# Gate and up projections of a ConvFFN: blocks 4 to 23 in pairs, seven block products in place of eight

**Profiler page.** One profiled execution on the slowest core, in us unless ns is written; L12 is line 12 of the kernel. 1 busy time (PEld: TensorE's weight loads), 2 busy tenths in 40 slices (PEclk: granted clock), 3 DMA queues, 4 the chain that ended last, 5 costly groups with the idle time before them and its releaser, 6 DMA issues.

```text
span 2273.1 us, 30294 instructions
## 1 busy us (share of the span) xinstructions
PE 2148.8 (95%) x12250; PEld 1729.2 (76%) x12250; DVE 792.0 (35%) x1657; ACT 444.3 (20%) x1014; POOL 364.6 (16%) x486
## 2 busy tenths in 40 slices
PE   7999987789999999999999999787899999999997
PEld 6789875456888888888887988554588888888885
DVE  3564336652431011022346623555623201211114
ACT  2430112232211111011225111222322110100111
POOL 2001213335110000000200021233411100000002
PEclk8999996889999999999999999777999999999998
DMA  9305351342432222222230153322312222222211
GB/s 278 79 1 177 121 186 38 149 121 75 122 97 74 75 74 66 74 75 74 58 78 19 60 192 107 127 112 112 85 37 75 83 66 74 75 74 66 74 38 45
DMA packets 246634, 205.22 MB, mean 90 GB/s; under 512 B 26808, under 2 KB 232352, under 8 KB 244064
## 3 DMA queue, kind: packets, MB, share of 16 engines
q1 hardware_dynamic: 231680, 126.13, 19.6%
q0 software_dynamic: 14816, 77.15, 9.3%
HBM read 197.09 MB, written 14.48 MB: 93 GB/s over the span
## 4 chain that ended last, share of the span: by engine, by line
PE 86%; DVE 8%; ACT 2%; issue 2%; DMA 0%; POOL 0%; SPq 0%; DVEq 0%; ACTq 0%
PE ps L377 71%; PE ps L497 5%; PE ps L498 5%; PE ps L558 2%; DVE ar L1928 1%; PE ps L546 1%; DVE ov L1701 1%; DVE ps L1874 1%; ACT ov L1392 1%; DMA ov<-in_x_prompt 0%; DVE wr L1928 0%; DVE ov L1713 0%; PE ps L586 0%; DVE ts L1553 0%; DVE sm L1874 0%
## 5 line engine op out<-in xcount | busy, mean ns | idle before, releaser
L377 PE MATMUL ps<-hT,wr 128*128 128x272 f32 x2304 | 537.2, 393 | 0.6 <-ACT ov L1324 0.6
L377 PEld LDWEIGHTS ps<-hT,wr 128*128 128x128 f32 x2304 | 438.6, 190 | 92.1 <-issue 1.4
L377 PE MATMUL ps<-hT,ar 128*128 128x272 f32 x1792 | 417.2, 393 | 0.8 <-ACT ov L1324 0.6
L377 PEld LDWEIGHTS ps<-hT,ar 128*128 128x128 f32 x1792 | 340.2, 190 | 72.2 <-issue 2.4
L377 PE MATMUL ps<-ov,wr 128*128 128x272 f32 x1024 | 240.8, 392 | 0.0
L377 PEld LDWEIGHTS ps<-ov,wr 128*128 128x128 f32 x1024 | 193.9, 190 | 39.5
L2040 DVE TENSOR_SCALAR ov<-ov,par 128x560 f32<-128x560 f32 x48 | 27.4, 571 | 457.8 <-ACT ov L1487 437.5
L377 PE MATMUL ps<-ov,ar 128*128 128x272 f32 x768 | 180.1, 393 | 2.0 <-DVE hT L1916 2.0
L377 PEld LDWEIGHTS ps<-ov,ar 128*128 128x128 f32 x768 | 145.5, 190 | 32.1 <-issue 2.4
L497 PE MATMUL ps<-ar,w 128*128 128x256 f32 (+1 forms) x576 | 166.1, 370 | 0.0
L498 PE MATMUL ps<-ar,w 128*128 128x256 f32 (+1 forms) x576 | 164.6, 367 | 0.0
(11 more groups left out here) (315 smaller groups left out, 2227.1 us busy)
## 6 DMA issues: line engine op xcount, KB each, us to landing
wr<-in_ffn_w_in SPq DMA_DIRECT2D x53, 512.0 KB, 3.8
ar<-in_ffn_w_in SPq DMA_DIRECT2D x43, 512.0 KB, 3.7
wr<-in_ffn_w_down SPq DMA_DIRECT2D x27, 512.0 KB, 4.0
ar<-in_ffn_w_down SPq DMA_DIRECT2D x21, 512.0 KB, 4.0
ar<-in_cache_win_kv POOLq DMA_DIRECT2D x4, 2048.0 KB, 8.6
out_s_win<-in_cache_win_kv SPq DMA_DIRECT2D x16, 508.0 KB, 8.2
wr<-in_w_in SPq DMA_DIRECT2D x14, 512.0 KB, 3.7
ar<-in_w_in SPq DMA_DIRECT2D x12, 512.0 KB, 3.6
```

Of the source, the lines that this page charges most:

```text
L377: mm = lambda o, a, b, st, sp: nc.tensor.matmul(o, a, b, start=st, stop=sp)
```

**Old kernel.**

- median of the runs: 2275.26 us
- the profiled execution: 2274.94 us, span 2273.1 us
- mean granted TensorE clock: 0.954
- TensorE busy: 2148.8 us (95%)
- VectorE, ScalarE, GpSimd busy: 792.0, 444.3, 364.6 us
- HBM traffic: 211.6 MB, 93 GB/s over the span

**Computes.**

```python
def _ffn(h, prefix, lp):
    u, g = jnp.split(h @ lp['ffn_w_in'], 2, axis=-1)
    gc, state = _causal_dwconv(g, prefix, lp['ffn_conv_w'], lp['ffn_conv_b'])
    return (jax.nn.gelu(gc) * u) @ lp['ffn_w_down'], state
```

**Patch.** For f from F2 = 4 on, gate blocks are made two at a time, f and f + 1, and up blocks likewise. `units` lists them so: g f, g f+1, u f, u f+1. Write A for the weights of block f, B for those of f + 1, each cut in an upper half (k 0 to 3, index 1) and a lower half (k 4 to 7, index 2), and X for the input, cut in the same way and by token half: X1, X2 for the first 272 tokens, Y1, Y2 for the last. Four outputs are wanted, two blocks by two token halves, each a sum of two block products, so eight. The scheme makes seven:

- sums of inputs, once a layer, on VectorE: T1 = Y1 - X1, T2 = Y2 - T1, T3 = Y2 - Y1, T4 = X2 - T2
- sums of weights, once a pair and kind: S1 = B1 + B2, S2 = S1 - A1, S4 = A2 - S2 on VectorE, S3 = A1 - B1 on GpSimd
- products: P1 = A1 X1, P6 = S2 T2, P7 = S3 T3, P5 = S1 T1, then A2 X2 (onto P1 in its bank), B2 T4 (onto P7), S4 Y2 (onto P5)
- outputs: with U = P1 + P6, block f is P1 + A2 X2 and U + P5 + S4 Y2; block f + 1 is U + P7 + B2 T4 and U + P7 + P5.

So P1, P7 and P5 are copied by ScalarE (`copy_part`) before their bank takes the next product, and the sums with U are done by VectorE (`first_parts`, `add_gates`, `multiply`) and GpSimd (`last_parts`). A set of one kind uses four banks, gate 4 to 7 and up 0 to 3.

Each product is four matmuls of 128x128 by 272 columns. TensorE's order in the diff (`project_pair`):

```diff
+                    product(0, wa, lambda k: hT[:, k, hs(0)], True).then_inc(sem("part_done"), up("part_done", key + (1,)))
+                    pe.wait_ge(sem("w_summed"), after("w_summed", key))
+                    pe.wait_ge(sem("tokens_summed"), after("tokens_summed", l))
+                    product(1, s2, lambda k: T2[:, k, :], True).then_inc(sem("part_done"), up("part_done", key + (6,)))
+                    pe.wait_ge(sem("w_summed_p"), after("w_summed_p", key))
+                    product(2, s3, lambda k: T3[:, k, :], True).then_inc(sem("part_done"), up("part_done", key + (7,)))
+                    product(3, s1, lambda k: T1[:, k, :], True).then_inc(sem("part_done"), up("part_done", key + (5,)))
+                    pe.wait_ge(sem("part_copied"), after("part_copied", key + (1,)))
+                    product(0, wa[:, 4:8], lambda k: hT[:, 4 + k, hs(0)], False).then_inc(sem("projected"), up("projected", key + (11,), frees=[("w", unit_no[key])]))
+                    pe.wait_ge(sem("part_copied"), after("part_copied", key + (7,)))
+                    product(2, wb[:, 4:8], lambda k: T4[:, k, :], False).then_inc(sem("projected"), up("projected", key + (21,), frees=[("w", unit_no[l, x, f + 1])]))
+                    pe.wait_ge(sem("part_copied"), after("part_copied", key + (5,)))
+                    product(3, s4, lambda k: hT[:, 4 + k, hs(1)], False).then_inc(sem("projected"), up("projected", key + (12,)))
```

ScalarE, for a pair:

```diff
+                    for f in range(max(r * FR, F2), (r + 1) * FR, 2):
+                        for which in (1, 7, 5):
+                            copy_part("g", f, which)
+                        ac.wait_ge(sem("projected"), after("projected", (l, "g", f, 11)))
+                        gate_free(f)
+                        act(gpad[0][:, 2:2 + TH], pst[:, pair_bank["g"], 0:TH], ACT.Copy).then_inc(sem("g_copied"), up("g_copied", (l, f), frees=[("psum", (l, "g", f, 0))]))
+                        ac.wait_ge(sem("g_copied"), now("g_copied"))
+                        copy_part("u", f, 1)
+                        gelu_gate(f)
+                        copy_part("u", f, 7)
+                        gelu_gate(f + 1)
+                        copy_part("u", f, 5)
```

VectorE, for a pair, and its weight sums:

```diff
+                v(tt(T1, hT[:, 0:4, hs(1)], hT[:, 0:4, hs(0)], ALU.subtract))
+                v(tt(T2, hT[:, 4:8, hs(1)], T1, ALU.subtract))
+                v(tt(T3, hT[:, 4:8, hs(1)], hT[:, 0:4, hs(1)], ALU.subtract))
+                tt(T4, hT[:, 4:8, hs(0)], T2, ALU.subtract).then_inc(sem("tokens_summed"), up("tokens_summed", l))
...
+                    v(tt(s1, wb[:, 0:4], wb[:, 4:8], ALU.add))
+                    v(tt(s2, s1, wa[:, 0:4], ALU.subtract))
+                    tt(s4, wa[:, 4:8], s2, ALU.subtract).then_inc(sem("w_summed"), up("w_summed", (l, x, f)))
...
+                    for f in range(max(r * FR, F2), (r + 1) * FR, 2):
+                        sum_weights("u", f)
+                        add_gates(f)
+                        ve.wait_ge(sem("g_copied"), after("g_copied", (l, f)))
+                        convolve(f)
+                        ve.wait_ge(sem("last_summed"), after("last_summed", (l, "g", f)))
+                        convolve(f + 1)
+                        if (f + 2) % FR:
+                            sum_weights("g", f + 2)
+                        multiply(f)
```

The sums T lie in `ar`, the sums S in the tile of `w1`. So what was loaded there early has moved:

```diff
-                    cache((l + 1) * A0 + 1)
...
+                if l < DEPTH - 1:
+                    po.wait_ge(sem("projected"), after("projected", (l, "u", FT - 2, 12)))
+                    po.wait_ge(sem("act_ready"), after("act_ready", (l, FT - 2)))
+                    cache((l + 1) * A0 + 1)
...
-                    small(l + 1)
+                if l and n == unit_no[l - 1, "down", (RND - 1, 0)] + NW:
+                    small(l)
```

More of the change, by code:

```diff
@@ L54 @@
 NW, NA, NTS = 9, 3, 5
+F2 = 4
 K_ID, K_ROT, K_CH, K_CAUS, K_GSUM, K_HM, K_CMPM, K_NEWM, K_WINM, K_REP, K_PICK = \
@@ L857, in _, with project_pair, product @@
                                lambda k, h: pe.wait_ge(sem("h_ready"), after("h_ready", (l, 2, k, h))), between)
-                for r in range(RND):
[L859 to L862, removed]
+                def project_pair(x, f):
+                    key, b = (l, x, f), pair_bank[x]
+                    wa, wb = weights((l, x, f)), weights((l, x, f + 1))
+                    for i in range(4):
+                        claim(key + (i,), (b + i,))
+                    S.bank_of[key] = b
+                    s1, s2, s3, s4 = w_sums(x)
+                    def product(i, w, rhs, first):
+                        for k in range(4):
+                            j = nc.tensor.matmul(pst[:, b + i, 0:TH], w[:, k, :], rhs(k), start=first and k == 0, stop=k == 3, skip_group_check=True)
+                        return j
+                    product(0, wa, lambda k: hT[:, k, hs(0)], True).then_inc(sem("part_done"), up("part_done", key + (1,)))
[11 more added lines that the diff above has]
+                    product(3, s4, lambda k: hT[:, 4 + k, hs(1)], False).then_inc(sem("projected"), up("projected", key + (12,)))
@@ new lines, in _, with rd @@
+                for r in range(RND):
+                    if r == 0:
+                        project((l, "g", 3), hr, (l, "g", 3))
+                        project((l, "u", 3), hr, (l, "u", 3))
+                    for f in range(max(F2, r * FR), (r + 1) * FR, 2):
+                        project_pair("g", f)
+                        project_pair("u", f)
+                    def rd(k, h):
+                        f = r * FR + k
+                        pe.wait_ge(sem("act_ready"), after("act_ready", (l, f)))
+                        if f > F2 and f % 2:
+                            pe.wait_ge(sem("act_ready_p"), after("act_ready_p", (l, f)))
@@ new lines, in sum_weights @@
+                def sum_weights(x, f):
+                    for e in range(2):
+                        n = unit_no[l, x, f + e]
+                        po.wait_ge(sem(f"w_loaded{n % NW}"), after(f"w_loaded{n % NW}", n))
+                    if f > F2:
+                        po.wait_ge(sem("projected"), after("projected", (l, x, f - 2, 12)))
+                    n = unit_no[l, x, f]
+                    nc.gpsimd.tensor_tensor(w_sums(x)[2], wv(n)[:, 0:4], wv(n + 1)[:, 0:4], ALU.subtract).then_inc(sem("w_summed_p"), up("w_summed_p", (l, x, f)))
+                    po.wait_ge(sem("w_summed_p"), now("w_summed_p"))
@@ new lines, in first_parts @@
+                def first_parts(x, f):
+                    u2 = part_of(x, 3)
+                    ve.wait_ge(sem("part_done"), after("part_done", (l, x, f, 6)))
+                    ve.wait_ge(sem("part_copied"), after("part_copied", (l, x, f, 1)))
+                    if f > F2:
+                        ve.wait_ge(sem("last_summed"), after("last_summed", (l, x, f - 2)))
+                    tt(u2, pst[:, pair_bank[x] + 1, 0:TH], part_of(x, 0), ALU.add).then_inc(sem("u2_ready"), up("u2_ready", (l, x, f), frees=[("psum", (l, x, f, 1))]))
+                    ve.wait_ge(sem("u2_ready"), now("u2_ready"))
+                    return u2
```

183 lines of the change are left out of this document (149 added, 34 removed).

**Effect.** Faster: a run takes 3.1% less time than it did.

The changed kernel takes 2206.55 us (median of 4 runs, 2203.96 to 2208.98), the kernel before, beside it, 2276.66 (4 runs): ratio 0.9688, 95% interval 0.9675 to 0.9700, so 71 us less by the ratio. The prediction was 2202.0 with a range of 2197 to 2222. The profiled execution took 2204.61 us, its span 2202.8, against 2274.94 and 2273.1 before.

What follows compares the result with a forecast made beforehand. The prediction took TensorE, busy 95% of the span and unbroken through each ConvFFN, as the bound: 2274.9 - 73.4 (matmul rows) + 0.5 (edges) = 2202.0 us, range 2197 to 2222.

Steps and rivals of the forecast that it cites:

- The rows: TensorE in the ConvFFN: 160 matmuls or 320 rows fewer at 0.2293 us each, 73.4 us saved.
- Volume of the other engines: Per pair of 25.7 us: VectorE 13.0 us, GpSimd about 9.5, ScalarE 4.6, so none becomes the bound.
- The long chain: Up set, last gate sums through convolutions and Gelus to ScalarE's copy of part 5: 7.75 us, slack 3.2 us.
- Rival A: TensorE waits for part 5 in each up set; at a chain of 12.5 us, 30 us more, 2232 us; chance 0.05.
- The last product: VectorE's last product of a pair ends 1.3 us after the up set, costed at nothing.
- Token sums: Four VectorE sums at the stage's start, 6 us in a 5.43 us hole; convolution 0 some 0.6 us late, TensorE unaffected.
- The moved loads: Layer 2's 19 small loads on SyncE and eight cache gathers on GpSimd (10 us), moved to the stage's end, both hidden.
- Edges of 0.5 us: A term of 0.5 us for edges, added to the forecast time.
- Rival B: Same chain at 14.7 us or more eats the 73.4 us gain, each further us costing 20; chance 0.02.
- Rival D: Clock falls in the new sets because TensorE rests at waits; at 0.79, 137 us more, 2339 us; chance 0.03.
- The row of 584 ns: A 272-column VectorE SBUF sum beside GpSimd; scaled to 512 columns, 1.10 us, it made VectorE's pair sum 15.5 us.

Runs made afterwards that it cites:

- The eighth product: The changed kernel with the product of part 5 made twice in each set, 32 matmuls again: 2274.91 us, ratio 0.9993 to the kernel before.
- block 8: The changed kernel with pairs only from block 8 on, blocks 4 to 7 as before: 2219.41 us, ratio 0.9755 to the kernel before.
- the down pairs: The changed kernel with down blocks 2 to 7 of the first two rounds also in pairs by seven products: 2181.28 us, ratio 0.9585.
- The kernels with six and nine copies: The changed kernel with six or nine extra ScalarE copies before its copy of part 5 in each up set: 2222.70 and 2283.11 us.
- n = 9: The changed kernel with nine extra ScalarE copies before the copy of part 5 in each up set: 2283.11 us, ratio 1.0035 to the kernel before.
- n = 8: The changed kernel with eight extra ScalarE copies before the copy of part 5 in each up set: 2263.58 us, one run.

**Why the prediction was right.**

- **The rows: right.** 320 fewer, 0.2292 us each, 36.66 us a layer against 36.7 forecast. The eighth product, block 8 and the down pairs (12 sets, 22.0 us computed and 22.0 in the stages) confirm the price three times. One reading behind it was wrong without effect: the pieces of 541.07 us hold only the first 16 rows of the last down round. Its other rows stand behind them, in pieces of 3.67 us for 16, which is 0.229 us a row all the same.
- **Volume of the other engines: right.** The window of one pair (columns as above) has VectorE busy 13.38 us (13.0 forecast), ScalarE 4.50 (4.6) and GpSimd 9.41 (9.5):

```profile
831.64:857.31 25.67, 25.67 (x114) 21.28 (x112) 13.38 (x22) 4.50 (x11) 9.41 (x14) 1.00 0.29 83
```
The terms were not all right. The last SBUF product takes 0.99 us in the mean, not 0.58, while the other one takes 0.44 as if alone; GpSimd's sum of parts (L1238) takes 0.88 in the mean, not 0.76, and its differences 1.3 to 1.6 against 1.43.
- **The long chain: right to 0.25 us.** 8.0 us against 7.75, slack 3.0 against 3.2. The kernels with six and nine copies show that it, and no other wait, takes over when it is 3.0 us later. Rival A was the right place to look, and did not come.
- **The last product: mis-sized.** In that pair it ends 1.9 us after the up set (0.20 + 0.44 + 0.04 + 1.23), where I had 1.3. Hidden all the same.
- **Token sums: mis-sized.** 1.29 us each, so 5.2 and not 6, and the hole of 5.43 us takes them whole. The convolution behind them starts at 638.69, 94.96 us after the stage's first matmul; before, it was 634.33 - 539.37 = 94.96. So it is not late at all, where I had 0.6 us.
- **The moved loads: right in cost, wrong in length**, as told above. The gathers hold GpSimd from 1046.29 to 1056.06, the 10 us forecast.
- **Edges of 0.5 us: not found.** The two stages themselves account for 73.3 of the 73.4.
- **Rival B** needs the copy 6.7 us later. Its price of 20 us of time for each us was too small once rests are long: 2.96 us of lateness cost about 80 us, 4 us a pair, because 16 of its 20 rests bring a fall of the clock besides. So a chain of 8.0 + 5.9 = 13.9 us already ate more than the whole gain, where I had 14.7 as the point.
- **Rival D** was judged rightly for this kernel, since it takes rests and there are none. But I priced it as a clock of 0.79 over the whole stage. The runs show a price for each rest: nothing besides the lateness up to 1.65 us, and 1.69 us more for 8 of 20 at 2.31 and 16 of 20 at 2.96.

The Trainium skill, page "TensorE: Matmul & The Clock Gate", section "A second HAM failure mode: psum-queue depth-cycling", says that going round PSUM banks can bring small rests between matmul groups that let the clock swing. The trace agrees on the consequence of rests (0.51 after 2.7 us). It does not agree that walking banks makes them: four banks a set, 40 sets, clock 1.00.

The trace shows how VectorE and GpSimd meet. In the changed kernel:

```profile
831.98 1.27 POOL L1231 TENSOR_TENSOR w<-ar 128x512 f32<-128x512 f32 x1 [1.69 <-PE ps L880]
832.32 1.23 DVE L2248 TENSOR_TENSOR ov<-ov 128x272 f32<-128x272 f32 x1
```

The product alone takes 0.44 us. It starts in the middle of GpSimd's difference, which ends at 833.25, and itself ends at 833.55, 0.30 us later. The row of 584 ns in the prediction hides the same thing. It is a mean of ten sums of 0.44 us, alone, and 22 beside GpSimd, 21 of them of 0.64 us and one of 0.93. One of the 21, in the kernel before:

```profile
613.39 0.76 POOL L1149 TENSOR_TENSOR xT<-xT,ov 128x272 f32<-128x272 f32 x1 [0.97 <-DVE ov L1583]
...
613.81 0.64 DVE L1586 TENSOR_TENSOR xT<-xT,ov 128x272 f32<-128x272 f32 x1
```

GpSimd ends at 614.15, VectorE at 614.45, again 0.30 us later. The same 0.29 to 0.31 us stand behind all 22 of these, behind each of the 14 long products of the changed kernel, whose start finds 0.93 us of GpSimd's instruction left, and behind the products of 0.58 us in the kernel with the difference on VectorE, which find 0.28 us left. The Trainium skill, page "SBUF — State Buffer", section "SBUF: two separate sides", says that the two engines' common ports are locked for a whole instruction and that the later one stands still. The trace agrees: an end that follows GpSimd's by the same 0.30 us, whatever was left of it, is a wait for that end and not a slower rate. So 584 ns was no rate to scale by the columns.

**What to carry to other kernels.**

Where one engine runs without a gap, price a change by that engine's rows, and then look for the one chain that could make it wait. Read its slack from a timeline, and test it by delaying its last link in steps. Lateness beyond the slack is paid once per repetition, and on TensorE it may be paid again in the clock: here after some rests at 2.31 us of lateness and most at 2.96, after none at 1.65. Before making a helper engine faster, ask whether its wait ends anything: a product at half its time gained nothing here.

**What the runs showed that I had not expected.**

- The granted clock falls after TensorE has gone back to work: the n = 9 kernel's rest ended at 842.72, and the window 842 to 844 still has 1.00, the next 0.51. With n = 8 a rest of 2.04 us was followed by a fall at 809 but not at 838.9 or 866.9.
- Recorded idle of TensorE is 0.27 us less than what the rest costs (0.72 recorded, 0.99 in the period).
- A VectorE instruction of 272 columns with two SBUF inputs that starts during a GpSimd sum ends 0.30 us after it: 0.44 us alone, and 0.58, 0.64 and 1.23 us where 0.28, 0.34 and 0.93 us of GpSimd's were left.
- The same 19 small loads hold SyncE's queue for 25 us in their new place, where the gathers also run, and for 10.4 in the old one. That the gathers are the cause was not tried.
